# A fused hybrid encoder layer on eight cores: turning the convolution's x by transposing DMAs

### What is the reference?

```python
def causal_conv(xbc, hist, conv_w, conv_b):          # width 4, then SiLU
    ...
def ssd_mixer(z, xbc, dt_raw, conv_hist, h0, ...):
    xbc, new_conv = causal_conv(xbc, conv_hist, conv_w, conv_b)
    xs, Bm, Cm = jnp.split(xbc, [SSD_WIDTH, SSD_WIDTH + SSD_GROUPS * SSD_STATE], axis=-1)
    xh = xs.reshape(b, L, SSD_HEADS, SSD_HEAD_DIM)    # 16 heads x 64
    ...
    y, h_new = ssd_scan(xh, dt, A, Bm, Cm, h0)        # uses xh * dt
    y = y + d_skip[:, None] * xh
    y = y.reshape(b, L, SSD_WIDTH) * jax.nn.silu(z)
    ...                                               # grouped RMSNorm

def trunk_layer(x, c, ...):
    h = rms_norm(x, norm_mix_w) * (1.0 + sc1) + sh1
    u, z, xbc, dt_raw = jnp.split(h @ w_in, [...], axis=-1)
    ya, new_pool = pool_mixer(u, ...)
    yb, new_conv, new_h = ssd_mixer(z, xbc, dt_raw, ...)
    x = x + g1 * (jnp.concatenate([ya, yb], axis=-1) @ w_out)
    h = rms_norm(x, norm_ffn_w) * (1.0 + sc2) + sh2
    f = jnp.square(jax.nn.relu(h @ w_ff1 + b_ff1)) @ w_ff2 + b_ff2
    return x + g2 * f, new_pool, new_conv, new_h
```

### What was edited?

In tiles 1 to 15, x is turned by one transposing DMA per block. The convolution's SiLU writes x into `XC` block by block, and the DMA reads a block there and writes `xD`, from which VectorE makes `xdt` and then scales `xD` in place. The eight TensorE transposes stay for tile 0 and the sample tile. The DMA of a block waits until the block before it has added `xD` into y; that of block 0 waits for norm 2's transposes, which read the same buffer, and for the first eight convolution chunks. Aside from that, the first pair of output weight chunks is staged in the upper half of `catT`, and its load is issued ahead of the last input weight stores instead of behind the last projection of tile 0.

```diff
--- before.py
+++ after.py
@@ -34,6 +34,7 @@
 B2_SLOTS = (32, 35, 38, 41)
 WIN_SLOTS = {0: (2, 0), 1: (2, 1), 2: (2, 2), 4: (2, 3), 6: (3, 0), 8: (3, 1), 10: (3, 2), 12: (3, 3), 14: (3, 4)}
 C1_SLOTS = (54, 56, 58, 60)
+XT_TILES = range(1, 16)
 
 
 class Ev:
@@ -224,6 +225,9 @@
     U_p = G1[:, UO:UO + 4216].rearrange("p (k s t) -> p k s t", k=8, s=1)
     U_s = G1[:, UO:UO + 992].rearrange("p (k s t) -> p k s t", k=8, s=4)
     XC = sb("XC", [128, 12, 512], BF16)
+
+    XCb = XC[:, 0:8, :].rearrange("p k t -> p (k t)")
+    XCv = XCb.rearrange("p (b k c) -> p b k c", b=4, k=8)
     zs = sb("zs", [128, 4, 1024], BF16)
     SM = sb("SM", [128, 4216], BF16)
     PSCR = [SM[:, 0:2108].bitcast(F32), SM[:, 2108:4216].bitcast(F32)]
@@ -266,7 +270,9 @@
     rows = sb("rows", [128, 4, 1024])
     ast = [fnwb[:, 0:256], fnwb[:, 256:512]]
     rowt = rows[0:6, :, :]
-    chunk_a = [[G1[:, o + 2048 * j:o + 2048 * (j + 1)].bitcast(F32) for j in range(2)] for o in (0, 12288)]
+    catY = catT[:, 8:16, :].rearrange("p k t -> p (k t)")
+    chunk_a = [[buf[:, 2048 * j:2048 * (j + 1)].bitcast(F32) for j in range(2)]
+               for buf in (catY, G1[:, 12288:16384], G1[:, 0:4096], G1[:, 12288:16384])]
     chunk_b = [TS[:, 1024 * j:1024 * (j + 1)] for j in range(2)]
     pwT = h2[:, :, :].rearrange("p k t -> p (k t)").bitcast(F32).rearrange("p (g k c) -> p g k c", g=4, k=2)
     PS = [nc.alloc_psum_tensor(f"ps{j}", [128, 1024], F32) for j in range(4)]
@@ -315,6 +321,7 @@
     d_so = sem("d_so")
     d_np = sem("d_np")
     d_cst = sem("d_cst")
+    d_xt = sem("d_xt")
     d_st = [sem("d_st0"), sem("d_st1")]
     po_const, po_ident = ev("po_const"), ev("po_ident", 2)
     ac_A, dv_A, ac_cT = ev("ac_A"), ev("dv_A"), ev("ac_cT")
@@ -474,6 +481,9 @@
     def y_turned(i, b):
         return pe_yt.at(0, b) if i == 0 else (d_cat, 64 * (i - 1) + 16 * (b + 1))
 
+    def xt_ready(i, b):
+        return d_xt, 16 * (4 * (i - XT_TILES[0]) + b + 1)
+
     def cat_done(i, b):
         return ac_cat.at(0, b) if i == 0 else y_turned(i, b)
 
@@ -552,9 +562,9 @@
             for n in range(2):
                 for dk in range(2):
                     if c < 2:
-                        ins = mm(bank(n), pwT[:, g, dk, c * 128:(c + 1) * 128], chunk_a[g % 2][dk][:, n * 512:(n + 1) * 512], dk, 2)
+                        ins = mm(bank(n), pwT[:, g, dk, c * 128:(c + 1) * 128], chunk_a[g][dk][:, n * 512:(n + 1) * 512], dk, 2)
                     else:
-                        ins = mm(bank(n)[0:6, :], pbv[:, 2 * g + dk, :], chunk_a[g % 2][dk][:, n * 512:(n + 1) * 512], dk, 2)
+                        ins = mm(bank(n)[0:6, :], pbv[:, 2 * g + dk, :], chunk_a[g][dk][:, n * 512:(n + 1) * 512], dk, 2)
             ins.then_inc(pe_w.sem, 1)
 
         def unit(s):
@@ -770,9 +780,10 @@
             else:
                 w.wait_ge(*dv_dtr.at(i))
             pt = bank(4).bitcast(BF16)
-            for kc in range(8):
-                ins = e.transpose(out=pt[0:Q, kc * 128:(kc + 1) * 128], in_=XC[:, kc, c0:c1], identity=ident_b[:, :])
-            ins.then_inc(pe_xt.sem, 1)
+            if i not in XT_TILES:
+                for kc in range(8):
+                    ins = e.transpose(out=pt[0:Q, kc * 128:(kc + 1) * 128], in_=XC[:, kc, c0:c1], identity=ident_b[:, :])
+                ins.then_inc(pe_xt.sem, 1)
             if b == 0 and (i == 1 or not t.p):
                 w.wait_ge(*dv_h2.at(i - 1))
             elif b == 0:
@@ -803,7 +814,7 @@
                 w.wait_ge(*dv_h2.at(i - 1))
             elif k == 0 and i > 0:
                 w.wait_ge(*dv_ht.at(i - 1, 3))
-            if k == 1:
+            if k == 1 and i not in XT_TILES:
                 w.wait_ge(*dv_xD.at(i, b))
             if k == 2:
                 w.wait_ge(*ac_bt.at(i, b))
@@ -1130,7 +1141,10 @@
         def x_silu(t, m):
             i, T = t.i, t.T
             w.wait_ge(*dv_tap.at(i, 3 * (m - m % 2) + 4 + m % 2))
-            act(XC[:, m, 0:T], tst[:, m % 4, 0:T], AF.Silu).then_inc(ac_conv.sem, 1)
+            if i in XT_TILES and m < 8:
+                act(XCv[:, :, m, :], tst[:, m % 4, :].rearrange("p (b c) -> p b c", b=4), AF.Silu).then_inc(ac_conv.sem, 1)
+            else:
+                act(XC[:, m, 0:T], tst[:, m % 4, 0:T], AF.Silu).then_inc(ac_conv.sem, 1)
 
         def u_evac(t, m):
             i, T, S, L = t.i, t.T, t.S, t.L
@@ -1295,6 +1309,7 @@
         def ssd_cat(t, b):
             i, Q = t.i, t.Q
             w.wait_ge(*pe_yt.at(i, b))
+            w.wait_ge(*pe_w.at(0, 2))
             act(catT[:, 8:16, b * Q:(b + 1) * Q],
                 bank(5).bitcast(BF16)[:, 0:8 * Q].rearrange("p (k q) -> p k q", k=8), AF.Identity).then_inc(ac_cat.sem, 1)
 
@@ -1640,8 +1655,12 @@
 
         def ssd_in(t, b):
             i, Q = t.i, t.Q
-            w.wait_ge(*pe_xt.at(i, b))
-            pxv = bank(4).bitcast(BF16)[0:Q, 0:1024].rearrange("p (h d) -> p h d", h=16)
+            if i in XT_TILES:
+                w.wait_ge(*xt_ready(i, b))
+                pxv = xD[:, :].rearrange("p (h d) -> p h d", h=16)
+            else:
+                w.wait_ge(pe_xt.sem, 4 * (i if t.p else XT_TILES[0]) + b + 1)
+                pxv = bank(4).bitcast(BF16)[0:Q, 0:1024].rearrange("p (h d) -> p h d", h=16)
             if b > 0:
                 w.wait_ge(*pe_yd.at(i, b - 1))
                 w.wait_ge(*po_xdtd.at(i, b - 1))
@@ -2123,6 +2142,16 @@
             w.wait_ge(*ac_yn.at(t.i, b))
             e.dma_start_transpose(out=catT[:, 8:16, b * t.Q:(b + 1) * t.Q], in_=ynb[0:t.Q, :]).then_inc(d_cat, 16)
 
+        def x_tr(t, b):
+            if t.i not in XT_TILES:
+                return
+            if b > 0:
+                w.wait_ge(*dv_y3.at(t.i, b - 1))
+            else:
+                w.wait_ge(*n2_turned(tiles[t.i - 1]))
+                w.wait_ge(*ac_conv.at(t.i, 7))
+            e.dma_start_transpose(out=xD.rearrange("p (k c) -> p k c", k=8), in_=XCb[:, b * 1024:(b + 1) * 1024]).then_inc(d_xt, 16)
+
         def stg_in(t, b):
             src = xp[t.seq, t.ti * 512 + b * 128:t.ti * 512 + (b + 1) * 128, :] if t.p else xs[:, :]
             e.dma_start(out=xstg[0:t.bs, b, :], in_=src).then_inc(d_stg[b], 16)
@@ -2185,7 +2214,7 @@
 
         def chunk_in_a(g):
             for j in range(2):
-                e.dma_start(out=chunk_a[g % 2][j], in_=wout_d[2 * g + j]).then_inc(d_wc[g % 2], 16)
+                e.dma_start(out=chunk_a[g][j], in_=wout_d[2 * g + j]).then_inc(d_wc[g % 2], 16)
 
         def chunk_in_b(g):
             for j in range(2):
@@ -2266,6 +2295,7 @@
             ada_in(h)
         win_out(3)
         e.dma_start(out=pwT.rearrange("p g k c -> p (g k c)"), in_=poolw_d[:, :]).then_inc(d_pw, 16)
+        chunk_in_a(0)
         for r in range(4, 7):
             win_out(r)
         w.wait_ge(*ac_conv.at(0, 11))
@@ -2273,7 +2303,6 @@
         for h in range(10, 12):
             ada_in(h)
         w.wait_ge(*pe_z.at(0, 7))
-        chunk_in_a(0)
         w.wait_ge(*po_us.at(0))
         w.wait_ge(*dv_pl.at(0, 13))
         chunk_in_b(0)
@@ -2372,8 +2401,10 @@
                 ring_load(S_P[i + 1] + s)
             if i > 0:
                 norm2_tr(t)
+            x_tr(n, 0)
             for s in range(7):
                 ff_load(i, s)
+            x_tr(n, 1)
             if n.last:
                 caches_out(n)
             if t.last:
@@ -2381,7 +2412,10 @@
                 row_in(n, RG1)
             ff_load(i, 7)
             y_tr(n, 0)
-            for s in range(8, 12):
+            for s in range(8, 10):
+                ff_load(i, s)
+            x_tr(n, 2)
+            for s in range(10, 12):
                 ff_load(i, s)
             y_tr(n, 1)
             if i > 0 and n.p:
@@ -2396,8 +2430,9 @@
                 for b in range(n.nb):
                     w.wait_ge(*ydone(i - 1, b))
                     x_in(n, b)
-            for s in range(13, 15):
-                ff_load(i, s)
+            ff_load(i, 13)
+            x_tr(n, 3)
+            ff_load(i, 14)
             y_tr(n, 2)
             ff_load(i, 15)
             ff_out(i, 14)
```

### What did one profiled run look like?

One profiled execution on the slowest core, in us unless ns is written; L12 is line 12 of the kernel. 1 busy time (PEld: TensorE's weight loads), 2 busy tenths in 40 slices (PEclk: granted clock), 3 DMA queues, 4 the chain that ended last, 5 costly groups with the idle time before them and its releaser, 6 DMA issues.

```text
span 3512.0 us, 54241 instructions; the slowest of 8 cores (3467.3 to 3512.0 us)
## 1 busy us (share of the span) xinstructions
PE 3372.1 (96%) x18044; PEld 1583.0 (45%) x18044; DVE 2353.2 (67%) x2805; ACT 1602.2 (46%) x3045; POOL 1353.1 (39%) x819
## 2 busy tenths in 40 slices
PE   6789789999999999999999999999999999999998
PEld 3334344444444444444444444444444444444534
DVE  2747559587685848667685857758585866858561
ACT  3446335363544526353543635354452635455341
POOL 1222333535343453534334353534335252434431
PEclk9989999999999999999999999999999999999999
DMA  9966979868677575656757575665657565665966
GB/s 235 280 239 142 139 199 207 230 169 243 182 199 208 156 229 159 214 175 194 207 168 223 159 226 166 195 191 189 191 152 235 159 216 177 189 196 167 298 201 225
DMA packets 290906, 696.45 MB, mean 198 GB/s; under 512 B 196462, under 2 KB 197230, under 8 KB 226240
## 3 DMA queue, kind: packets, MB, share of 16 engines
q1 hardware_dynamic: 284588, 649.96, 60.2%
q0 software_dynamic: 6048, 43.03, 7.5%
HBM read 624.61 MB, written 65.85 MB: 197 GB/s over the span
## 4 chain that ended last, share of the span: by engine, by line
PE 85%; DVE 5%; DMA 4%; issue 3%; ACT 2%; SPq 0%; POOL 0%; DVEq 0%; ACTq 0%; POOLq 0%
PE ps L503 83%; DVE sb_SM L1393 2%; DMA sb_ring<-w_ff_r 1%; DVE sb_G L1393 1%; DVE sb_ytm L1393 1%; PE ps L774 1%; ACT sb_G L1002 1%; DMA sb_Ab<-rows 1%; ACT sb_nbuf L1002 0%; DMA sb_G<-w_out_r 0%; DMA sb_G<-xp 0%; DMA sb_G<-w_ada_r 0%; DVE sb_TS L1393 0%; DVE sb_TS L1401 0%; PE ps L578 0%
## 5 line engine op out<-in xcount | busy, mean ns | idle before, releaser
L503 PE MATMUL ps<-sb_ring,sb_G 128*128 128x512 bf16 x5136 | 1153.8, 380 | 23.8 <-DMA sb_ring<-w_ff_r 17.8
L503 PE MATMUL ps<-sb_h,sb_ring 128*128 128x512 bf16 x4096 | 926.1, 380 | 1.6 <-DMA sb_ring<-w_ff_r 0.8
L503 PEld LDWEIGHTS ps<-sb_ring,sb_G 128*128 128x128 bf16 x5136 | 497.3, 98 | 614.3 <-issue 34.0
L503 PEld LDWEIGHTS ps<-sb_h,sb_ring 128*128 128x128 bf16 x4096 | 396.5, 98 | 474.2 <-issue 9.8
L1912 POOL TENSOR_TENSOR sb_xres<-sb_xres,sb_TS 128x512 f32<-128x512 f32 x260 | 333.5, 1286 | 663.3 <-DVE sb_TS L1393 663.1
L1002 ACT ACTIVATE sb_G<-ps,sb_vecs 128x512 bf16<-128x512 f32 x512 | 351.0, 686 | 467.2 <-PE ps L503 466.9
L503 PE MATMUL ps<-sb_G,sb_ring 128*128 128x512 bf16 (+1 forms) x2592 | 561.0, 378 | 1.9 <-ACT sb_TS L1002 1.9
L503 PE MATMUL ps<-sb_ring,sb_catT 128*128 128x512 bf16 (+1 forms) x2080 | 455.9, 381 | 0.8 <-DVE sb_rows L1393 0.8
L1393 DVE TENSOR_TENSOR sb_G<-sb_G 128x512 bf16<-128x512 bf16 x512 | 369.7, 741 | 114.2 <-ACT sb_G L1002 110.5
L1393 DVE TENSOR_TENSOR sb_TS<-ps,sb_rows 128x512 f32<-128x512 f32 x260 | 178.5, 690 | 373.1 <-PE ps L503 373.1
L1401 DVE SCALAR_TENSOR_TENSOR sb_TS<-sb_G,sb_vecs,sb_TS 128x512 f32<-128x512 bf16 (+1 forms) x612 | 401.6, 731 | 4.8 <-ACT sb_TS L1002 4.7
(11 more groups left out here) (185 smaller groups left out, 3101.4 us busy)
## 6 DMA issues: line engine op xcount, KB each, us to landing
sb_ring<-wff_b SPq DMA_DIRECT2D x227, 1024.0 KB, 5.8
sb_ring<-win_b SPq DMA_DIRECT2D x108, 1024.0 KB, 5.6
sb_ring<-wout_b SPq DMA_DIRECT2D x64, 1024.0 KB, 5.6
sb_ring<-w_ff_r POOLq DMA_DIRECT2D x34, 1024.0 KB, 12.4
sb_xres<-xp SPq DMA_DIRECT2D x64, 512.0 KB, 10.1
y_p<-sb_xres SPq DMA_DIRECT2D x64, 512.0 KB, 8.8
sb_G<-xp SPq DMA_DIRECT2D x60, 512.0 KB, 7.0
sb_G<-w_ada_r SPq DMA_DIRECT2D x16, 1024.0 KB, 11.3
```

What stands on the lines that cost most here:

```text
L503: return e.matmul(out, lhsT=lhsT, rhs=rhs, start=(k == 0), stop=(k == n - 1))
```

### How fast was the old version?

| | |
|---|---|
| median of 3 runs | 3520.47 us (3517.38 to 4105.76) |
| profiled execution | 3513.49 us |
| its span on the slowest core | 3512.0 us (the cores: 3467.3 to 3512.0 us) |
| TensorE matmul busy | 3372.1 us, 96% |
| VectorE busy | 2353.2 us, 67% |
| ScalarE busy | 1602.2 us, 46% |
| GpSimd busy | 1353.1 us, 39% |
| HBM traffic | 197 GB/s over the span |

### What was expected?

The prediction took TensorE as the limit in the steady stage (busy 1021.27 of 1030 us). Its terms, -26 + 3 + 3 - 4 = -24 us, led from 3520 to 3496 us, range 3480 to 3522.

### What happened to the run time?

New time over old: 1.0117, so slower.

The changed kernel takes 1.0117 times as long as the kernel before, 95% interval 1.0083 to 1.0152: about 41 us more on 3520, where 24 us less were forecast. Each kernel was run twelve times, and the ratio leaves out the runs in which four or more cores showed a lower granted clock, so that six of the changed kernel's count, of 3532.44 to 3551.94 us.

A forecast was written before the change was run, and what follows sets the result against it.

The forecast's parts named there:

- Transposes removed, 0.44 us a block, 26 us: TensorE's queue: eight transposes fewer in each of 60 blocks, 26 us less, with 3 us taken off for a growing state wait.
- Block 0, where the DMA would only hold up the first feed-forward loads by some 6 us: Sync queue, block 0: its DMA delays the first feed-forward loads some 6 us, but these are issued some 20 us early.
- The later blocks, 6.7 us of room against 6.8 us to land, 3 us in all: Blocks after block 0: VectorE waits a microsecond or two for x in many blocks, adding 3 us in all.
- It has idle time, and TensorE takes the scaled x only some five slots later: VectorE in the later blocks: its idle time and TensorE's late use of x keep the cost of waits at 3 us.
- The first output weight chunk, loaded earlier: 4 us gained: Start of the kernel: TensorE's single 7.3 us wait for the first output chunk shrinks; with DMA 98% busy, 4 us gained.
- The way to the other side: Late x holds VectorE, then TensorE, 1 us in each of 45 later blocks; slipped weight loads add 10 us: 3551 us.

### Why was the prediction wrong?

**The main cause.** The kernel became 1.17% slower because in tiles 1 to 4 the transposing DMA of x lands too late, and it does so because it meets the casting loads of the feed-forward weights, which run only around these tiles. The DMA of block 2 of tile 1 was issued at 362.16 us and VectorE had x at 394.20; TensorE stood for 18.6 us, until 399.19, as it needed a result that VectorE makes after x is scaled. Tiles 1 to 4 grew from 812.5 to 872.6 us together. With the casting loads replaced by plain loads of 1 MB on the same queue, and everything else of the change in, they took 804.9 us (one run, whose feed-forward layer computes with other weights); with x turned by DMA in tiles 6 to 15 alone they took 809.6 us and the ratio was 0.9981 (0.9949 to 1.0014). What in a casting load does it stays open, and so does whether the stores by which the kernel writes the cast weights back must stand beside it: the landings above 8.3 us in blocks 0 to 2 all had both beside them.

**Transposes removed, 0.44 us a block, 26 us.** The forecast took eight transposes off TensorE's queue in each of 60 blocks. The price of a block was right and its yield was not. The ten tiles from 5 on should have gained 1.76 us each and gained 0.8 (2005.7 us together, against 2013.4, in the kernel with DMAs in tiles 6 to 15 alone). Behind the transposes stands the B/C product, which writes a PSUM bank from which VectorE has yet to add to the state of the block before. Without them TensorE reaches it earlier and waits: between 1100 and 3300 us the wait for VectorE's update of the state is 13.4 us in 22 places, before the change 1.1 us in 2. The prediction saw this wait and took 3 us off for the run; over the quiet tiles it eats more than half of the gain.

**Block 0, where the DMA would only hold up the first feed-forward loads by some 6 us.** Right: no core waited for x in block 0 of any tile, and on the slowest core TensorE waited 2.0 us in the whole run for the stored feed-forward weights.

**The later blocks, 6.7 us of room against 6.8 us to land, 3 us in all.** This is the step that failed. The forecast let VectorE wait a microsecond or two in many blocks and put 3 us on it for the run. The 6.8 us were the median of a whole run, for the DMAs that turn y. In the quiet tiles, from 5 on, x lands in 3.1 us in blocks 0 to 2 and in 8.1 us in block 3 (medians), and blocks 1 and 2 have no wait at all; between 235 and 700 us the median is 11.3 us and the longest 31.9. The trace of before could tell. There, between 300 and 500 us, the DMAs that turn y took (least, median, most)

```profile
DMA to landing us min/median/max: 9.8/19.1/45.9
```

and TensorE did not wait for them, as y was not needed soon. It did stand 17.8 us for a casting load in the same stretch, on that core alone. A median over all tiles priced the one stage in which it does not hold, and the term of 3 us came to some 60.

**Block 3 stands behind 2 MB.** Not foreseen. Just ahead of that DMA the sync queue issues four loads of 512 KB for the next tile. The DMA then took 12.02 us to issue in tile 2, and VectorE waited 11.9 us there on the slowest core. With these loads issued behind it, the waits of block 3 vanished from tile 5 on, tiles 1 to 4 got 28.8 us back, and the ratio was 1.0057 (1.0029 to 1.0084). This wait and the casts add up: with plain loads in place of the casting ones, block 3 of tiles 3 and 4 waited 7.3 and 6.5 us instead of 13.8 and 10.2, with the casts all in tile 0's MLP 2.3 and 2.9.

**"It has idle time, and TensorE takes the scaled x only some five slots later", said of VectorE.** Beside the point, also where it is true of x. VectorE works in order, and behind its multiply by dt stand the masking of the B/C product (37.1 us of TensorE's wait, in two places) and, in block 3, the evacuations of the second feed-forward matmuls' PSUM banks (34.4 us in four waits), which TensorE needs at once. Slack was there for waits of 2 to 4 us: in the ten late tiles they cost 1.5 us together at most (2007.2 us with them, 2005.7 without). Waits of 10 us and more came through.

**The first output weight chunk, loaded earlier: 4 us gained.** The right direction. With that part alone the ratio was 0.9989 (0.9950 to 1.0027), too little for the runs to show; by the traces of eight cores the first tile is 6.3 us shorter.

**The way to the other side.** The prediction named late x that holds VectorE and through it TensorE, at 1 us for each of 45 blocks, and 10 us of slipped weight loads, 3551 us in all, and gave it little weight. The mechanism is the one that came, but not evenly: some 60 us in four tiles, next to nothing in the others. That 3551 us lies near the measured time, some 3561, is luck. The sum, with the measured terms, is +60 for tiles 1 to 4, -6 for the ten from 5 on, -9 for tile 0 and +3 for what stands ahead of and behind them, 48 us: the mean of the eight cores' spans grew from 3480.9 to 3528.6 us. The runs, by the slowest core, give 41 us; in the profiled execution of the kernel before, the slowest core was the one that a casting load had held up.

### What carries over to other kernels?

Before work is moved from an engine to a DMA on whose landing an in-order engine will stand, look up how long like DMAs take in each stage, above all in those with casting loads or large loads just ahead on the same queue; a median over the run hides them, and where they now have slack nothing shows it. Ask not when the moved result is needed, but what stands behind it in its reader's queue. And where the removed instructions stood ahead of a wait, count only what that wait leaves.

### What did the runs show of the hardware?

Among casting loads a transposing DMA is slowed far beyond its bytes. The DMA of a block writes 256 KB as 1056 packets under 512 B and lands 3.1 us after its issue in quiet tiles (median). Among casting loads it took up to 31.9 us on the slowest core, and the whole core moved 106 GB/s meanwhile at a DMA share of 1.07, where the quiet tiles between 1500 and 3000 us moved 196 at 0.64. From 345 to 430 us the same program with plain loads moved 219 GB/s at a share of 0.72, and with casting ones 151 at 1.01. On the same core and stretch of the kernel before, with casting loads and without the DMAs of x, it was 210 at 1.02; only core 3, which a casting load held up there, moved 141 at 1.03. The casting loads themselves do not land later for the change, in the median: 11.3 us between 235 and 700 us on core 6, 11.5 before.

The Trainium skill, "DMA: Bandwidth & Descriptors", section "Queues, rings and completion order", says that each DMA engine takes turns between the queues that have work, one packet at a time. The traces agree so far that the packets of both queues run in the same stretch (60.1% and 40.3% of the engines' time from 345 to 430 us). Whose packet waits for whose they do not show, and with plain loads on that same queue the three DMAs between 340 and 440 us landed in 3.1 to 9.9 us, so taking turns with plain packets does not make 31.9. The Trainium skill, "Advanced Engine Details and Errata", section "X-Bar Transpose (TRN2)", says that transposing DMAs are as fast as regular ones. Nothing here contradicts it: between 362 and 394 us, where the transposing ones landed after 31.9 and 31.6 us, the regular stores of 1 MB landed after 24.2 (median of two).

TensorE's idle time had a second price. After it had stood for 18.6 us its granted clock was 0.75 over the next 20 us, between its levels of 1.2 and 2.4 GHz. The kernel before, on core 3 among the same casts from 354 to 382 us, had 1.00 with TensorE busy for 27.70 of 28 us, and 0.84 from 432 to 452 us, after its wait of 17.8 us.
